# Down projections of a two-layer decoder step as seven half-size block products, accumulated in PSUM over the whole contraction

## The diff under test

The 2816 x 1024 weight is cut into 2 x 2 blocks (even and odd 128-row pieces of the contraction, left and right 512 output columns), the hidden tile into even and odd pieces by two token halves of 544. Seven products in place of eight are formed, each over all 11 pieces of its half of the contraction, for 4 output blocks of 128 and two banks of 272 tokens; a product stays in PSUM until its contraction is complete. A step loads 4, 4 or 3 weight pieces of 128 x 128, and runs them all for one bank, then for the other. Four of the seven weight operands are sums of blocks: GpSimd makes them ahead of the projection (for layer 0 at the kernel's start, for layer 1 behind the embedding products of layer 0) and stores them to DRAM. Sums of hidden tiles are made in SBUF during the product before, by GpSimd and, for two products, VectorE as well. The accumulation of 11 groups into `y` goes; ScalarE and VectorE combine the seven results. Squares of the norm are taken by token halves. The core of the diff:

```diff
+KSUBS = ((0, 4), (4, 4), (8, 3))
+DN_STEPS = 4 * len(KSUBS)
+DN_SUBS = PRODUCTS * DN_STEPS
+DN_RAWS, DN_HIS, DN_LANDS = 6, 4, 3
+DN_ORDER = (R11, R12, F3, F2, R22, F1, F4)
+DN_PAIRS = (1, 2, 0)
+DN_BLOCK = {R11: (0, 0), R12: (0, 1), R22: (1, 1)}
+DN_SUM = {F3: 0, F2: 1, F1: 2, F4: 3}
+DN_QUARTER = (0, 2, 1, 0, 2, 3, 1)
+DN_KEPT = (0, 2)
+DN_TAKEN = (1, 3, 4, 5, 6)
+SUM_BATCHES = 4 * len(KSUBS)
 
 
 QUARTERS = ((0, 0), (1, 1), (1, 0), (0, 1))
...
+                def weights_in(sub):
+
+                    (p, m, ks), n = sub_of(sub), DN_SUBS * layer + sub
+                    (k0, nk), j = KSUBS[ks], DN_ORDER[p]
+                    if sub >= 2 + DN_RAWS:
+                        sp.wait_ge(dn_used, DN_USED0 + DN_SUBS * layer + sub - DN_RAWS + 1)
+                    if sub >= DN_LANDS:
+                        sp.wait_ge(dn_landed[sub % DN_LANDS], 16 * (DN_SUBS // DN_LANDS * layer + sub // DN_LANDS))
+                    tile = dn_raw_of(layer, sub)[:, 0:nk * P]
+                    if j in DN_BLOCK:
+                        sp.dma_start(tile.rearrange("p (k n) -> p k n", k=nk), down_block(wd, *DN_BLOCK[j], m, k0, nk))\
...
+                def formed(p, k):
+
+                    out = moving_raw(p, k)
+                    pool.wait_ge(moving_landed[2 if k >= 8 else k // 4], 16 * (PRODUCTS * layer + p + 1))
+                    if p in (2, 5):
+                        a = k // 2
+                        other = other_raw(a, 2)[:, k % 2:k % 2 + 1, :]
+                        pool.wait_ge(other_landed[a % 2], 16 * (UNITS * (layer + 1) + 3 * (p == 5) + a // 2 + 1) + (KEY_PAGES + OTHERS) * layer)
+                    else:
+                        other = moving_hi(p - 1, k).bitcast(F32)
+                        pool.wait_ge(moving_hi_ready, MOVING_HI0 + tile_count(layer, p - 1, k))
+                    G_TT(out, out, other, ALU.add if p == 3 else ALU.subtract).then_inc(moving_first, 1)
...
+                def sums_out(x):
+
+                    m, (k0, nk), r, turn = batch(x)
+                    a11, a12, a21, a22 = (t[:, 0:nk * P] for t in wsum[sets[r]])
+                    done = 4 * (SUM_BATCHES * layer + x)
+                    pool.wait_ge(wsum_landed[r], WSUM_LANDED0[r] + 64 * (turn + 1))
+                    G_TT(a21, a11, a21, ALU.subtract).then_inc(wsum_made, 1)
+                    pool.wait_ge(wsum_made, WSUM_MADE0 + done + 1)
+                    G_TT(a22, a22, a21, ALU.subtract).then_inc(wsum_made, 1)
+                    pool.wait_ge(wsum_made, WSUM_MADE0 + done + 2)
+                    G_TT(a11, a22, a11, ALU.add).then_inc(wsum_made, 1)
+                    G_TT(a12, a12, a22, ALU.subtract).then_inc(wsum_made, 1)
+                    pool.wait_ge(wsum_made, WSUM_MADE0 + done + 4)
+                    for f, t in enumerate((a21, a22, a11, a12)):
+                        pool.dma_start(wsum_dram[layer, f, m, :, k0 * P:(k0 + nk) * P], t).then_inc(wsum_stored[r], 16)
+
...
+                def weights_high(sub):
+
+                    nk = KSUBS[sub % len(KSUBS)][1]
+                    act_e.wait_ge(dn_landed[sub % DN_LANDS], 16 * (DN_SUBS // DN_LANDS * layer + sub // DN_LANDS + 1))
+                    if 2 <= sub < 2 + DN_HIS:
+                        act_e.wait_ge(product_done, PRODUCTS * UNITS * (layer + 1))
+                    elif sub >= 2:
+                        act_e.wait_ge(dn_used, DN_USED0 + DN_SUBS * layer + sub - DN_HIS + 1)
+                    A(dn_hi_of(layer, sub)[:, 0:nk * P], dn_raw_of(layer, sub)[:, 0:nk * P], ACT.Copy).then_inc(dn_hi_ready, 1)
...
+                def tile_high(p, k):
+
+                    if p in (2, 5):
+                        act_e.wait_ge(moving_first, FIRST0 + formed_count(layer, p, k))
+                    elif p in (3, 4):
+                        act_e.wait_ge(moving_second, SECOND0 + twice_count(layer, p, k))
+                    else:
+                        act_e.wait_ge(moving_landed[2 if k >= 8 else k // 4], 16 * (PRODUCTS * layer + p + 1))
+                    if p == 1 and k == 0:
+                        for q in range(4):
+                            act_e.wait_ge(hid_stored[q], 16 * GROUPS * (layer + 1) + KEY_PAGES * layer)
+                    A(moving_hi(p, k), moving_raw(p, k), ACT.Copy).then_inc(moving_hi_ready, 1)
+
...
-                def hidden_low(g, c):
-
-                    r = g % HIDS
-                    dve.wait_ge(hid_hi_ready, GROUPS * layer + g + 1)
-                    ins = TT(hid_lo[r][:, c, :], hid_raw[r][:, c, :], hid_hi[r][:, c, :].bitcast(F32), ALU.subtract)
-                    if c:
-                        ins.then_inc(hid_ready, 1)
-
...
+                def weights_low(sub):
+
+                    nk = KSUBS[sub % len(KSUBS)][1]
+                    dve.wait_ge(dn_hi_ready, DN_HI0 + DN_SUBS * layer + sub + 1)
+                    TT(dn_lo_of(layer, sub)[:, 0:nk * P], dn_raw_of(layer, sub)[:, 0:nk * P],
+                       dn_hi_of(layer, sub)[:, 0:nk * P].bitcast(F32), ALU.subtract).then_inc(dn_lo_ready, 1)
+
+                def tile_second(p, k):
+
+                    dve.wait_ge(moving_first, FIRST0 + formed_count(layer, p, k))
+                    TT(moving_raw(p, k), moving_raw(p, k), moving_lo(p - 1, k).bitcast(F32),
+                       ALU.add if p == 3 else ALU.subtract).then_inc(moving_second, 1)
+
+                def tile_low(p, k):
+
+                    dve.wait_ge(moving_hi_ready, MOVING_HI0 + tile_count(layer, p, k))
+                    TT(moving_lo(p, k), moving_raw(p, k), moving_hi(p, k).bitcast(F32), ALU.subtract)\
+                        .then_inc(moving_lo_ready, 1)
+
+                def down_taken(p, m):
+
+                    dve.wait_ge(dn_used, DN_USED0 + item_done(layer, p, m))
+                    got = down_product(p, m)
+                    if p == 1:
+                        dve.wait_ge(dn_kept, KEPT0 + kept_count(layer, 0, m))
+                        ins = TT(wide(y_part(0, m, 0)), got, wide(y_part(1, m, 0)), ALU.add)
+                    elif p == 3:
+                        ins = TT(wide(y_part(0, m, 1)), got, wide(y_part(1, m, 0)), ALU.add)
+                    elif p == 4:
+                        dve.wait_ge(third_sum, THIRD0 + 4 * layer + m + 1)
+                        ins = TT(wide(y_part(1, m, 0)), got, wide(y_part(1, m, 1)), ALU.add)
+                    elif p == 5:
+                        dve.wait_ge(dn_taken, TAKEN0 + taken_count(layer, 4, m))
+                        TT(wide(y_part(1, m, 1)), got, wide(y_part(1, m, 1)), ALU.add)
+                        ins = TT(wide(y_part(0, m, 1)), got, wide(y_part(0, m, 1)), ALU.add)
                     else:
-                        TT(yy, yy, acc(m, t), ALU.add).then_inc(acc_free, 1)
-
-                def down(g):
-
-                    slab, blk = dn0 + 2 * g, dblk + C * g
-                    if g:
-                        dve.wait_ge(acc_free, blk * NT + ACCS)
-                    for m in range(C):
-                        for t in range(NT):
-                            down_added(blk, m, t)
-                        if m == 1:
-                            lo(slab + 1)
-                        elif m == 2:
...
+                    for k in range(8, GROUPS):
+                        tile_low(0, k)
+                    weights_low(2)
+                    for step in range(DN_SUBS):
+                        p, i = divmod(step, DN_STEPS)
+                        if step and i % 3 == 0 and sub_of(step - 1)[0] in DN_TAKEN:
+                            down_taken(*sub_of(step - 1)[0:2])
+                        if step + 3 < DN_SUBS:
+                            weights_low(step + 3)
+                        if p + 1 in (3, 4) and i >= 2:
+                            tile_second(p + 1, i - 2)
+                            if i == DN_STEPS - 1:
+                                tile_second(p + 1, GROUPS - 1)
+                        if p + 1 < PRODUCTS and i >= 3:
+                            tile_low(p + 1, i - 3)
+                            if i == DN_STEPS - 1:
+                                tile_low(p + 1, GROUPS - 2)
+                                tile_low(p + 1, GROUPS - 1)
+                        if p == PRODUCTS - 1:
+                            if i == 3:
+                                inverse_dev(q)
+                            elif i >= 7:
+                                p_low(i - 7)
+                    n = SLAB0[f"pp{layer}"]
+                    lo(n)
+                    down_taken(PRODUCTS - 1, 3)
...
-                def down(g):
-
-                    n, blk, r, last = dn0 + 2 * g, dblk + C * g, g % HIDS, g == GROUPS - 1
-                    pe.wait_ge(hid_ready, GROUPS * layer + g + 1)
-                    for s in range(2):
-                        slab(n + s)
-                        for m in range(4):
-                            if g == 0 and s == 0 and m == 0:
-                                pe.wait_ge(part_taken, PARTS * UNITS * (layer + 1) - 1)
```

(153 more changed lines are left out.)

433 lines of the change are left out of this document (268 added, 165 removed).

## The computation

```python
D_MODEL, SEQ, DEC_BATCH, DEC_SEQ = 1024, 1024, 8, 8      # 1024 + 64 = 1088 token rows in all
D_FF = -(-8 * D_MODEL // (3 * 256)) * 256                # 2816

def swiglu(x, w_gate, w_up, w_down):
    return (jax.nn.silu(x @ w_gate) * (x @ w_up)) @ w_down

for i in range(DEPTH):                                   # DEPTH = 2
    ...                                                  # conv mixer (layer 0) or attention (layer 1)
    h = h + rmsnorm(swiglu(rmsnorm(h, norm_g[i, 2]), w_gate[i], w_up[i], w_down[i]), norm_g[i, 3])
    h = h + jax.nn.sigmoid(h @ w_ple_gate[i]) * (p[i] @ w_ple[i])
```

## Baseline

| what | value |
|---|---|
| median of 3 runs | 3030.23 us (3028.74 to 3033.85) |
| span of the profiled execution | 3029.2 us |
| TensorE matmul busy | 2972.5 us, 98% |
| VectorE busy | 1894.4 us, 63% |
| ScalarE busy | 1012.2 us, 33% |
| GpSimd busy | 783.2 us, 26% |
| DMA moved | 305.56 MB, mean 101 GB/s |
| `hid_raw<-hid_scratch` | x22, 1088.0 KB each, 5.2 us to landing |
| `raw<-in_w_down` | x42, 512.0 KB each, 6.2 us to landing |

### Its profile

How to read it: one execution, slowest core, us unless ns; L and a number is a source line. 1 busy time by engine, 2 the same in 40 slices (tenths; PEclk the granted TensorE clock), 3 DMA queues, 4 the chain that set the end, 5 groups by cost and what they waited for, 6 DMA issues and landing times.

```text
span 3029.2 us, 52682 instructions
## 1 busy us (share of the span) xinstructions
PE 2972.5 (98%) x21120; PEld 2847.2 (94%) x21120; DVE 1894.4 (63%) x2703; ACT 1012.2 (33%) x1711; POOL 783.2 (26%) x662
## 2 busy tenths in 40 slices
PE   8999999999999999999999999999999999999999
PEld 8999999999999999999978887669999999999998
DVE  5444266877787777453336666652767787766762
ACT  4111353222221116332235564443532222211262
POOL 1000004666650001000014651210146666300111
PEclk9999999999999999999999999999999999999999
DMA  3111112222232221123267976952212222322212
GB/s 111 43 44 46 43 50 65 76 72 82 72 123 87 86 94 42 43 102 112 96 162 177 201 136 216 397 228 101 71 50 72 86 71 72 112 109 91 73 49 73
DMA packets 248166, 305.56 MB, mean 101 GB/s; under 512 B 20853, under 2 KB 185717, under 8 KB 247682
## 3 DMA queue, kind: packets, MB, share of 16 engines
q1 hardware_dynamic: 223922, 222.59, 23.1%
q0 software_dynamic: 24016, 79.77, 8.6%
HBM read 238.47 MB, written 47.07 MB: 94 GB/s over the span
## 4 chain that ended last, share of the span: by engine, by line
PE 81%; DVE 4%; ACT 2%; issue 2%; DMA 0%; POOL 0%; DVEq 0%; ACTq 0%
PE psum L2841 20%; PE psum L2843 20%; PE psum L2842 20%; PE psum L2867 2%; PE psum L3476 2%; PE psum L3451 2%; PE psum L2861 2%; PE psum L2862 2%; PE psum L3436 1%; PE psum L3542 1%; PE psum L3437 1%; PE psum L3601 1%; PE psum L3404 1%; PE psum L3406 1%; PE psum L3405 1%
## 5 line engine op out<-in xcount | busy, mean ns | idle before, releaser
L2841 PE MATMUL psum<-xs_hi,form_high 128*128 128x272 f32 x1152 | 333.6, 290 | 10.9 <-DVE xs_lo L2252 10.9
L2843 PE MATMUL psum<-xs_hi,form_low 128*128 128x272 f32 x1152 | 334.1, 290 | 0.0
L2842 PE MATMUL psum<-xs_lo,form_high 128*128 128x272 f32 x1152 | 333.6, 290 | 0.0
L1168 ACT ACTIVATE w_hi<-raw 128x1024 fp32r<-128x1024 f32 x118 | 125.0, 1059 | 619.8 <-DVEq L1896 299.9
L2843 PE MATMUL psum<-hid_hi,w_lo 128*128 128x384 f32 (+1 forms) x1008 | 330.3, 328 | 0.0
L2841 PE MATMUL psum<-hid_hi,w_hi 128*128 128x384 f32 (+1 forms) x1008 | 329.9, 327 | 0.0
L2842 PE MATMUL psum<-hid_lo,w_hi 128*128 128x384 f32 (+1 forms) x1008 | 329.4, 327 | 0.0
L2383 DVE TENSOR_TENSOR y<-y,psum 128x384 f32<-128x384 f32 (+1 forms) x480 | 247.0, 530 | 117.1 <-PE psum L2843 116.6
L2861 PE MATMUL psum<-xs_hi,w_hi 128*128 128x384 f32 (+1 forms) x912 | 294.1, 327 | 0.0
L2862 PE MATMUL psum<-xs_hi,w_lo 128*128 128x384 f32 (+1 forms) x912 | 292.9, 326 | 0.0
L2841 PE MATMUL psum<-xs_hi,w_hi 128*128 128x384 f32 (+1 forms) x864 | 285.6, 330 | 0.2
(11 more groups left out here) (394 smaller groups left out, 7150.0 us busy)
## 6 DMA issues: line engine op xcount, KB each, us to landing
v_page<-in_cache_v POOLq DMA_DIRECT2D x64, 512.0 KB, 6.2
kpage<-in_cache_k SPq DMA_DIRECT2D x60, 512.0 KB, 7.5
hid_scratch<-gbuf SPq DMA_DIRECT2D x88, 272.0 KB, 2.1
hid_raw<-hid_scratch SPq DMA_DIRECT2D x22, 1088.0 KB, 5.2
raw<-in_w_down SPq DMA_DIRECT2D x42, 512.0 KB, 6.2
pair<-in_w_gate SPq DMA_DIRECT2D x36, 512.0 KB, 4.6
pair<-in_w_up SPq DMA_DIRECT2D x36, 512.0 KB, 4.9
raw<-in_w_in SPq DMA_DIRECT2D x24, 512.0 KB, 3.8
```

The lines of the kernel that those rows point to most:

```text
L1168: A(out[:, :], src[:, :], ACT.Copy).then_inc(hi_ready, 1)
L2841: M(out, wh, xh, start=first, stop=False)
L2842: M(out, wh, xl, start=False, stop=False)
L2843: return M(out, wl, xh, start=False, stop=last)
```

## Timing with the edit

The kernel now needs 0.89% more time.

| | before | after |
|---|---|---|
| median | 3032.04 us, 4 runs | 3058.81 us, 4 runs |
| ratio | | 1.0089, interval 1.0075 to 1.0103: 0.9% slower |
| span of the profiled execution | 3029.2 us | 3058.0 us |
| TensorE busy | 2972.5 us | 2940.2 us |
| down projection, layer 0, first matmul to the first of the embedding | 264.6 us | 275.0 us |

What follows compares the result with a forecast made beforehand. TensorE was taken to bound the down projections, at full clock. Gain 57 us, less 6 for VectorE beside GpSimd, 6 for the entry and 2 for weight sums, made 43 us: 2987 us, range 2970 to 3012.

Steps and rivals of the forecast that it cites:

- The matmul arithmetic: Down projections: 1584 matmuls, 260 us a layer, become 1848 of 125 ns, 231 us; gain 29 us a layer, 57 in all.
- VectorE beside GpSimd: Down projection products: VectorE's 26 us of work becomes 33 us or slightly above beside GpSimd's sums; charged 3 us a layer.
- the strongest way to the other side: Down projections: VectorE at 1.5 us throughout beside GpSimd, 52 us a layer, about 3085 us; slower given 0.07.
- The entry: Start of each down projection: the last hidden group must be stored, reloaded and split; charged 3 us a layer.
- The weight sums: GpSimd's sums of weight blocks lie beside a VectorE with room; charged 2 us.

Runs made afterwards that it cites:

- the undisturbed one: Loads of hidden tiles spread over the product and GpSimd's sums of hidden tiles left out, against the changed kernel: 2984.4 us, projections 236.7 and 237.0 us.

## Review

### Why the prediction was wrong

The prediction was 2987 us in a range of 2970 to 3012, with 0.9 for faster. Measured were 3058.8 us, 0.9% slower than before. The main cause: in the new down projections TensorE waits for weights whose low parts VectorE makes late, for two reasons. GpSimd's sums of hidden tiles slow VectorE's operations while they run, and a burst of large loads at the start of each product holds up the small weight loads in and behind it. With GpSimd's sums of hidden tiles left out the kernel took 3020.3 us (38.5 less), with the loads of hidden tiles spread over a product 3031.3 us (27.5 less), with both 2984.4 us (74.4 less). The change's gain in matmuls was there, and these waits ate all of it and more.

**The matmul arithmetic held.** The step was 1584 matmuls of 164 ns, 260 us a layer, against 1848 of 125 ns, 231 us. With GpSimd's sums of hidden tiles left out and the loads spread, which leaves TensorE's work as it is, the projections took 236.7 and 237.0 us against 264.6 and 264.5 before. That is a gain of 55.4 us where 57 was forecast (the 5 to 6 us above each sum, the transposes of `p` among them, stand on both sides). One sentence of it is wrong: 29 us of 260 are not half of the eighth that seven products in place of eight promise, but nearly all of it (32.5 us). The changed kernel's own projections took 275.0 and 273.6 us, so 75 us went to waits and clock.

**VectorE beside GpSimd was charged 3 us a layer; this term failed.** With the loads together GpSimd's sums of hidden tiles cost 38.5 us, with the loads spread 46.9: 19 to 23 us a layer. (In the second figure VectorE and ScalarE wait for the sums themselves too, 8.6 and 11.8 us in layer 0.) The step averaged over the product: 26 us of undisturbed work, 11 sums of GpSimd, "33 us or slightly above" in a product of 33. Its 1.0 us for a low part "beside GpSimd" is the middle of a row of 144 low parts that holds undisturbed ones of 0.68 us as well. GpSimd's sums come in a row, eleven in 16.6 us ahead of the fourth product, and while they run a VectorE operation with two SBUF inputs takes 1.7 to 1.9 us, not 0.7. A step of TensorE lasts 2.75 us, and in it VectorE must make one low part of weights, one of hidden tiles and, for two products, a second sum: 3.6 to 5.4 us beside GpSimd. The weights are split only three steps ahead. A stretch of some steps at that pace uses the lead up, and what VectorE has to spare later doesn't give TensorE its time back. With 44 unneeded GpSimd additions a layer put into the kernel without hidden sums, VectorE's operations went from 0.7 to 1.9 us again and the time from 2984.4 to 3063.8 us, a part of it since GpSimd's other work came late. The mechanism was foreseen, as the strongest way to the other side at about 3085 us, with 0.07 for a slower kernel. It was priced at 52 us a layer there, more than twice the 19 to 23 measured; that its 3085 us is nearer to 3058.8 than the forecast is in part luck, since the order of loads, which it left out, adds its share. The Trainium skill, in "SBUF — State Buffer", section "Who interferes with whom", says that a VectorE instruction with two SBUF inputs contends with a GpSimd instruction that reads SBUF, and that one with at most one SBUF input, outside the two-port modes, does not. This case's trace agrees: beside one row of GpSimd sums an operation on two SBUF tiles took 1.87 us and the next, on PSUM and one SBUF tile, 0.71 us.

**The order of loads was left out; this step was missing.** The prediction costed DMA nowhere. Spreading the loads won 27.5 us with GpSimd's sums in place and 35.9 us without them, 14 to 18 us a layer that the sum put at nothing. At the first step of each product SyncE issues three hidden loads, 2992 KB in all, for two of the products two more of 544 KB (4080 KB then), and the weight load of a later step behind them. DMA issues of the changed kernel around two such steps (xcount, KB each, us to landing):

```profile
odd_raw<-hid_scratch SPq DMA_DIRECT2D x2, 1088.0 KB, 6.3
xs_low<-hid_scratch SPq DMA_DIRECT2D x1, 816.0 KB, 9.0
dn_raw<-wsum_scratch SPq DMA_DIRECT2D x1, 192.0 KB, 8.9
```

```profile
xs_low<-hid_scratch SPq DMA_DIRECT2D x1, 544.0 KB, 10.7
dn_raw<-in_w_down SPq DMA_DIRECT2D x1, 192.0 KB, 11.8
```

Loads of 192 KB of these two kinds, whose medians over the stage are 2.4 and 3.5 us, land after 8.9 and 11.8 us. ScalarE takes its work in order, so it waited up to 14.9 us for a weight piece, with the hidden tiles behind it that had landed; then VectorE, then TensorE, 7.2 us at the longest. With only that weight load put ahead of the burst the kernel took 3046.3 us, with the burst spread as well 3031.3 us. The Trainium skill, in "DMA: Bandwidth & Descriptors", section "Queues, rings and completion order", says that on each DMA engine descriptors are consumed in ring order; the late landings of the small load agree.

**The clock was left out.** In layer 0's projection TensorE waited 29.3 us, and the stage is 38.3 us longer than the undisturbed one. The waits above the 1.2 us that this one has too make 28 us. The other 10 us are nearly all the granted clock's: it was 0.96 on average there, 1.00 in the kernel without the two causes. Four series of 12 to 21 matmuls, each right behind a gap of 2.6 to 7.5 us, start 0.23 us apart in place of 0.125, the pace of the 1.2 GHz level. With single ones elsewhere that is 87 matmuls, and about 9 us as an estimate.

**The entry was charged 3 us a layer, and cost less.** From the last gate/up matmul to the first of the projection it is 1.45 us in the changed kernel and 1.40 us before, starts taken, in both layers.

**The weight sums were charged 2 us and cost 7.1 us.** With GpSimd's sums of weight blocks left out, their traffic kept, the kernel took 3051.7 us. In the profiled executions 2.1 us came back ahead of the first projection and 6.9 us between the two. "Beside a VectorE with room" was the same mistake as above: the mean share of VectorE was low there, and yet TensorE came to wait for it, as these windows behind the first projection show, before, after, and with GpSimd's sums of weight blocks left out (us, busy us of TensorE's matmuls and weight loads, VectorE, ScalarE, GpSimd with xinstructions, granted clock, DMA share, GB/s):

```profile
1287.00:1387.00 100.00, 99.65 (x600) 97.75 (x599) 49.02 (x105) 31.17 (x81) 0.52 (x1) 1.00 0.26 88
```

```profile
1300.00:1400.00 100.00, 94.04 (x542) 92.45 (x541) 68.86 (x103) 29.86 (x79) 65.10 (x75) 0.97 0.57 201
```

```profile
1297.00:1397.00 100.00, 99.67 (x600) 96.78 (x599) 47.60 (x105) 29.34 (x79) 20.06 (x32) 1.00 0.52 174
```

VectorE does 105, 103 and 105 instructions in them, in 49.0, 68.9 and 47.6 us. TensorE makes 542 matmuls beside the sums and 600 in the other two, though the traffic stays at 174 GB/s in the third.

### What to carry to other kernels

When work is moved to GpSimd, price VectorE's instructions with two SBUF inputs at the pace of GpSimd's for as long as GpSimd is at work, and set that local pace against the steps of lead that the consumer has, not against the mean over a stage. When large loads start at a boundary, look at which small, urgent load is issued behind them or among them, and on which in-order engine its wait will hold up the rest. Two such causes hide a part of each other: each removed alone gave 27.5 and 38.5 us, both 74.4.

### What the runs showed of the hardware that was not expected

An operation of VectorE on two SBUF tiles of 128x544 took 0.71 us alone and 1.8 to 1.9 us beside GpSimd even when GpSimd worked on other tiles, about as long as GpSimd's own operation of 1.6 to 1.85 us; one with an input from PSUM kept 0.71 us. Small weight loads of 192 KB on the same queue landed after 2.4 to 3.5 us in the median and after 8.9 to 11.8 us behind 3 to 4 MB of loads. And a projection that moved 199 GB/s, with DMA engines 61% busy, kept TensorE busy for 235.9 us of 237, so that rate of traffic was no limit. Behind waits of TensorE the 1.2 GHz level of the clock cost about 9 us in one projection, on top of some 28 us of waits.
